# Delta-rule keys used unscaled: the norm and beta folded into the decay, the factors and the values

### What is the reference?

```python
k = l2norm(k)                                  # k * rsqrt(sum(k*k) + eps)
decay = exp(where(tril_incl, gam_i - gam_j, -inf))
kk = einsum('bhnid,bhnjd->bhnij', k, k)
a_mat = where(tril_strict, beta_i * kk * decay, 0)
rhs = [v * beta, k * (beta * exp(gam))]
sol = triangular_solve(eye + a_mat, rhs)       # unit lower triangular
qk = einsum(q, k) * decay;  q_dec = q * exp(gam);  k_dec = k * exp(gam_last - gam)
# scan over chunks: v_new = u - w S;  o = q_dec S + qk v_new;  S = S * g_last + k_dec^T v_new
```

### What does the change do?

The pair's keys are multiplied by themselves (`k_f` times `k_f`) without a scaled and transposed second factor. The factor beta over the squared norm goes into `decay`, and the norm into the values. The buffers `k_b` and `kbT`, two DVE products, eight TensorE transposes and two ACT copies per pair go, and so do the exponential of `gam` and the stage `kbT`. The reciprocal of the squared norm is now taken in `head_keys` from the variance, and ACT's square root, in place, waits for that reciprocal. The multiplication of `decay` on POOL waits for `fac`. The writing of a new `k_f` waits for POOL's `kbg`. The fill is divided anew.

```diff
-        head_v = steps("head_dve", ["hcol", "htot", "inv0", "vark", "rinvk", "fac"] + two("kb", "kd"))
+        head_v = steps("head_dve", ["hcol", "htot", "inv0", "vark", "rinvk", "fac"] + two("kd"))
...
-        FILL_WEIGHT = {"mid": fill((12, 5, 4, 3, 3, 1, 19), (2, 8, 9, 4, 1), (1, 2, 6), (7, 6, 5, 4), (6, 4, 6, 13)),
-                       "last": fill((9, 4, 4, 3, 2, 1, 18), (2, 8, 9, 7, 1), (1, 2, 6), (5, 5, 4, 4), (5, 12, 8, 0))}
+        FILL_WEIGHT = {"mid": fill((6, 7, 3, 3, 3, 21), (2, 9, 9, 4, 2), (2, 2, 6), (7, 6, 5, 4), (6, 4, 6, 13)),
+                       "last": fill((6, 7, 3, 3, 2, 19), (2, 8, 9, 7, 1), (1, 2, 6), (5, 5, 4, 4), (5, 12, 8, 0))}
...
 # POOL
-                    pool.wait_ge(head_v.sem, head_v.after(t, "rinvk"))
-                    nc.gpsimd.tensor_tensor(decay[s][:], decay[s][:], over_free(rinv[:, s, 1, :]), ALU.mult)
+                    pool.wait_ge(head_v.sem, head_v.after(t, "fac"))
+                    nc.gpsimd.tensor_tensor(decay[s][:], decay[s][:], over_free(fac[:, s, 0, :]), ALU.mult)
...
-                    nc.gpsimd.tensor_tensor(kbg_t[s][:], kbT[s][:], q_d[s][:], ALU.mult)
+                    nc.gpsimd.tensor_tensor(kbg_t[s][:], k_f[s][:], q_d[s][:], ALU.mult)
...
 # ACT
             def head_rest(l, i):
-                act.wait_ge(head_v.sem, head_v.after(t, "vark"))
+                act.wait_ge(head_v.sem, head_v.after(t, "rinvk"))
                 nc.scalar.activation(rinv[:, :, 1, :], rinv[:, :, 1, :], ACT.Sqrt)
...
-                evac("kbT", kbT, bz)
...
-                        last = copy(v_b[s][:, c, :], chunks(bx[s])[:, c, :], scale=hcol[:, s, 0, c:c + 1])
+                        last = copy(v_b[s][:, c, :], chunks(bx[s])[:, c, :], scale=rinv[:, s, 1, c:c + 1])
...
 # DVE
             def head_keys(l, i):
-                dve.wait_ge(head_a.sem, head_a.after(t, "sqrtk"))
-                V.reciprocal(rinv[:, :, 1, :], rinv[:, :, 1, :]).then_inc(head_v.step("rinvk"), 1)
+                dve.wait_ge(head_v.sem, head_v.after(t, "vark"))
+                V.reciprocal(k_part[:], rinv[:, :, 1, :]).then_inc(head_v.step("rinvk"), 1)
...
-                tt_(fac[:], hcol[:, :, 0:3, :], rinv...to_broadcast([P, 2, 3, NC]), ALU.mult)
+                tt_(fac[:], hcol[:, :, 0:2, :], k_part...to_broadcast([P, 2, 2, NC]), ALU.mult)
...
-                for s in range(2):
-                    tt_(k_b[s][:], chunks(bx[s]), over_free(fac[:, s, 0, :]), ALU.mult).then_inc(head_v.step(f"kb{s}"), 1)
...
+                        tt_(cols[:, :, 1, :], cols[:, :, 0, :], cols[:, :, 2, :], ALU.mult).then_inc(idx_v.step("bkd"), 1)
...
 # TensorE
                 d.issue(dense_after["start"])
                 for s in range(2):
-                    pe.wait_ge(head_v.sem, head_v.after(t, f"kb{s}"))
                     if i > 0:
                         pe.wait_ge(gdn_v.sem, gdn_v.after(t - 1, f"osc{s}"))
-                    columns(bz[s], k_b[s]).then_inc(gdn_p.step(f"kbT{s}"), 1)
-                d.issue(dense_after["kbT"])
-                for s in range(2):
-                    pe.wait_ge(gdn_a.sem, gdn_a.after(t, f"kbT{s}"))
-                    per_chunk(bz[s], k_f[s], kbT[s]).then_inc(gdn_p.step(f"kk{s}"), 1)
+                    per_chunk(bz[s], k_f[s], k_f[s]).then_inc(gdn_p.step(f"kk{s}"), 1)
```

More of the change, by code:

```diff
@@ L161, in hybrid_trunk @@
         small = sb("small", [16, 32])
-        fac = sb("fac", [2, 3, NC])
+        fac = sb("fac", [2, 2, NC])
+        k_part = sb("k_part", [2, NC])
         rinv = sb("rinv", [2, 2, NC])
@@ L208, in hybrid_trunk @@
         decay = per_head("decay", 5)
-        k_b = per_head("k_b", 6)
+        q_sq = per_head("q_sq", 6)
         k_sq = per_head("k_sq", 7)
@@ L217, in hybrid_trunk @@
         o_s = per_head("o_s", 12)
-        kbT = per_head("kbT", 13)
         o_sq = per_head("o_sq", 13)
@@ L385, in hybrid_trunk @@
                       + [n for t in TOPK_TILES for n in of_group("relu", 0, t)] + ["exp_x", "exp_alog", "exp_b"]
-                      + of_group("relu", 1, 1) + ["ln"] + of_group("relu", 1, 2) + of_group("relu", 1, 3) + ["egam", "ekd", "etot"])
+                      + of_group("relu", 1, 1) + ["ln"] + of_group("relu", 1, 2) + of_group("relu", 1, 3) + ["ekd", "etot"])
         idx_v = steps("idx_dve", ["cosr", "sinr"] + turned("k") + ["w_col", "ab_col"] + turned("0")
@@ L390, in hybrid_trunk @@
                       + ["lnm", "lny", "log1p", "relu", "soft", "g", "b1", "beta"] + of_group("acc", 1, 2) + of_group("acc", 1, 3)
-                      + ["total", "gam", "togo"] + [f"mask{t}" for t in TOPK_TILES] + ["ttz", "tz", "zrow"])
+                      + ["total", "gam", "togo", "bkd"] + [f"mask{t}" for t in TOPK_TILES] + ["ttz", "tz", "zrow"])
         idx_p = steps("idx_pe", ["w_tr"] + [n for g, t in GROUPS for n in of_group("lg", g, t)] + ["cum"])
@@ L394, in hybrid_trunk @@
         front_v = steps("front_dve", ["conv_w"] + [f"{w}{m}" for m in CV for w in ("t0_", "t1_", "t2_", "silu")])
-        STAGES = (["start", "kbT", "kk", "ot", "qk", "qt", "sub", "T0_"]
+        STAGES = (["start", "kk", "ot", "qk", "qt", "sub", "T0_"]
                   + [m for L in LOW for m in (f"P{L}_", f"Y{L}_", f"U{L}_")] + [f"P{LV[-1]}_", "vt", f"U{LV[-1]}_"]
@@ L412, in hybrid_trunk @@
         gdn_p = steps("gdn_pe", [m for st in STAGES if st not in ("start", "ot", "T0_", "kt", "gb") for m in marks(st)])
-        gdn_a = steps("gdn_act", two("kbT", "eg", "ztanh", "sqq") + ["qe"] + [f"P{L}_{r}" for L in QUADS for r in range(P // Q)]
+        gdn_a = steps("gdn_act", two("eg", "ztanh", "sqq") + ["qe"] + [f"P{L}_{r}" for L in QUADS for r in range(P // Q)]
                       + two("tmd", f"P{MID}_") + [f"ttd{r}" for r in reversed(range(P // Q))] + two(f"P{LV[-1]}_") + two("vb", *[f"{w}{c}_" for c in range(NC) for w in ("V", "osq")]) + ["osqrt"])
@@ L553, in head @@
                     pool.wait_ge(head_a.sem, head_a.after(t, f"exp{s}"))
-                    pool.wait_ge(head_v.sem, head_v.after(t, "rinvk"))
-                    nc.gpsimd.tensor_tensor(decay[s][:], decay[s][:], over_free(rinv[:, s, 1, :]), ALU.mult).then_inc(head_g.step(f"dr{s}"), 1)
+                    pool.wait_ge(head_v.sem, head_v.after(t, "fac"))
+                    nc.gpsimd.tensor_tensor(decay[s][:], decay[s][:], over_free(fac[:, s, 0, :]), ALU.mult).then_inc(head_g.step(f"dr{s}"), 1)
             def gdn(l, i, first):
@@ L588, in gdn @@
                     pool.wait_ge(gdn_a.sem, gdn_a.after(t, f"eg{s}"))
-                    nc.gpsimd.tensor_tensor(kbg_t[s][:], kbT[s][:], q_d[s][:], ALU.mult).then_inc(gdn_g.step(f"kbg{s}"), 1)
-                stages("start", "kbT", "kk", "ot", "qk", "qt")
+                    nc.gpsimd.tensor_tensor(kbg_t[s][:], k_f[s][:], q_d[s][:], ALU.mult).then_inc(gdn_g.step(f"kbg{s}"), 1)
+                stages("start", "kk", "ot", "qk", "qt")
                 for s in range(2):
@@ L733, in index @@
                 act.wait_ge(idx_v.sem, idx_v.after(l, "togo"))
-                nc.scalar.activation(cols[:, :, 1, :], cols[:, :, 3, :], ACT.Exp).then_inc(idx_a.step("egam"), 1)
                 nc.scalar.activation(cols[:, :, 2, :], small[:, 11, :].rearrange(by_head, c=NC), ACT.Exp).then_inc(idx_a.step("ekd"), 1)
@@ L827, in gdn @@
                     for c in range(NC):
-                        last = nc.scalar.activation(k_b[s][:, c, :], chunks(by[s])[:, c, :], ACT.Square, accum_out=rinv[:, s, 0, c:c + 1])
+                        last = nc.scalar.activation(q_sq[s][:, c, :], chunks(by[s])[:, c, :], ACT.Square, accum_out=rinv[:, s, 0, c:c + 1])
                     last.then_inc(gdn_a.step(f"sqq{s}"), 1)
@@ L1254, in front @@
                         dve.wait_ge(gdn_p.sem, gdn_p.after(ft - 1, f"{ {'v': 'vt', 'k': 'qk', 'q': 'qt'}[n]}{s}"))
-                        if n == "q":
-                            dve.wait_ge(gdn_g.sem, gdn_g.after(ft - 1, f"qd{s}"))
+                        if n != "v":
+                            dve.wait_ge(gdn_g.sem, gdn_g.after(ft - 1, f"{ {'k': 'kbg', 'q': 'qd'}[n]}{s}"))
                     dst = {"q": q_f, "k": k_f, "v": v_f}[n][s]
@@ L1301, in head_keys @@
                 t = l * PAIRS + i
-                dve.wait_ge(head_a.sem, head_a.after(t, "sqrtk"))
-                V.reciprocal(rinv[:, :, 1, :], rinv[:, :, 1, :]).then_inc(head_v.step("rinvk"), 1)
+                dve.wait_ge(head_v.sem, head_v.after(t, "vark"))
+                V.reciprocal(k_part[:], rinv[:, :, 1, :]).then_inc(head_v.step("rinvk"), 1)
                 dve.wait_ge(head_v.sem, head_v.after(t, "rinvk"))
-                tt_(fac[:], hcol[:, :, 0:3, :], rinv[:, :, 1, :].unsqueeze(2).to_broadcast([P, 2, 3, NC]), ALU.mult).then_inc(head_v.step("fac"), 1)
+                tt_(fac[:], hcol[:, :, 0:2, :], k_part[:].unsqueeze(2).to_broadcast([P, 2, 2, NC]), ALU.mult).then_inc(head_v.step("fac"), 1)
                 dve.wait_ge(head_v.sem, head_v.after(t, "fac"))
-                for s in range(2):
```

(5 more changed lines are left out.)

### What did one profiled run look like?

How to read it: one execution, slowest core, us unless ns; L and a number is a source line. 1 busy time by engine, 2 the same in 40 slices (tenths; PEclk the granted TensorE clock), 3 DMA queues, 4 the chain that set the end, 5 groups by cost and what they waited for, 6 DMA issues and landing times.

```text
span 2225.2 us, 35580 instructions
## 1 busy us (share of the span) xinstructions
PE 2190.8 (98%) x14164; PEld 1794.9 (81%) x14164; DVE 1147.2 (52%) x2171; ACT 1012.7 (46%) x2301; POOL 1079.1 (48%) x792
## 2 busy tenths in 40 slices
PE   8999999999999999999999999999999999999998
PEld 6778887888888888888877788878888888888886
DVE  7678885444442444440187778844445334444302
ACT  6556665555522433332365556655554233333222
POOL 4455545333355555554445366533334455555542
PEclk9999999999999999999999999999999999999999
DMA  4212212222233333333322212222222333333332
GB/s 155 72 54 61 65 53 59 76 76 76 72 97 98 92 98 96 99 95 99 86 80 75 59 56 59 60 58 76 76 76 77 99 96 94 96 99 95 99 95 90
DMA packets 98949, 183.39 MB, mean 82 GB/s; under 512 B 11105, under 2 KB 11361, under 8 KB 98785
## 3 DMA queue, kind: packets, MB, share of 16 engines
q1 hardware_dynamic: 98784, 181.12, 28.1%
HBM read 178.98 MB, written 2.10 MB: 81 GB/s over the span
## 4 chain that ended last, share of the span: by engine, by line
PE 92%; DVE 4%; ACT 3%; POOL 1%; issue 1%; DMA 0%; DVEq 0%; SPq 0%; POOLq 0%; ACTq 0%
PE bank L1626 89%; PE bank L1702 1%; ACT w_hi L640 1%; PE bank L2014 1%; DVE ob_lo L1066 1%; DVE conv_acc L1069 1%; POOL mt_even L581 0%; PE bank L1696 0%; DVE left L1280 0%; ACT decay L779 0%; DVE normalised L1069 0%; DVE rq L1066 0%; POOL w_lo L543 0%; DMA residual<-x_t 0%; POOL decay L555 0%
## 5 line engine op out<-in xcount | busy, mean ns | idle before, releaser
L543 POOL TENSOR_TENSOR w_lo<-w_raw,w_hi 128x512 fp32r<-128x512 f32 x668 | 928.1, 1411 | 1053.0 <-ACT w_hi L640 1052.9
L1626 PE MATMUL bank<-xn_hi,w_hi 128*128 128x512 f32 x1840 | 739.0, 402 | 4.8 <-DVE conv_acc L1069 4.0
L1626 PE MATMUL bank<-xn_hi,w_lo 128*128 128x512 f32 x1840 | 737.9, 401 | 0.0
L1626 PE MATMUL bank<-xn_lo,w_hi 128*128 128x512 f32 x1840 | 732.1, 398 | 0.0
L640 ACT ACTIVATE w_hi<-w_raw 128x512 fp32r<-128x512 f32 x668 | 384.9, 623 | 655.2 <-PE bank L1626 650.0
L1626 PEld LDWEIGHTS bank<-xn_hi,w_hi 128*128 128x128 f32 x1840 | 346.2, 188 | 81.0 <-DVE conv_acc L1069 7.7
L1626 PEld LDWEIGHTS bank<-xn_hi,w_lo 128*128 128x128 f32 x1840 | 346.2, 188 | 72.2 <-issue 5.8
L1626 PEld LDWEIGHTS bank<-xn_lo,w_hi 128*128 128x128 f32 x1840 | 346.2, 188 | 70.1 <-issue 1.9
L1066 DVE TENSOR_TENSOR residual<-residual,bank 128x512 f32<-128x512 f32 x32 | 22.0, 686 | 252.8 <-PE bank L1626 252.4
L1626 PE MATMUL bank<-mid_hi,w_hi 128*128 128x512 f32 x352 | 136.9, 389 | 0.0
L1626 PE MATMUL bank<-mid_lo,w_hi 128*128 128x512 f32 x352 | 136.9, 389 | 0.0
(11 more groups left out here) (276 smaller groups left out, 3325.4 us busy)
## 6 DMA issues: line engine op xcount, KB each, us to landing
w_raw<-w_tiles SPq DMA_DIRECT2D x668, 256.0 KB, 2.6
residual<-x_t SPq DMA_DIRECT2D x4, 512.0 KB, 6.4
out_t<-normalised SPq DMA_DIRECT2D x8, 256.0 KB, 2.2
rope<-rope SPq DMA_DIRECT2D x2, 512.0 KB, 6.4
mats<-mats SPq DMA_DIRECT2D x1, 448.0 KB, 3.4
vecs_all<-vecs SPq DMA_DIRECT2D x1, 129.0 KB, 8.2
mats<-mats SPq DMA_DIRECT2D x1, 128.0 KB, 7.5
vecs_all<-vecs SPq DMA_DIRECT2D x1, 4.0 KB, 1.7
```

The source lines that it names most:

```text
L543: nc.gpsimd.tensor_tensor(w_lo[j][:], w_raw[j][:], w_hi[j][:].bitcast(F32), ALU.subtract).then_inc(s_lo, 1)
L1626: return nc.tensor.matmul(out, lhsT, rhs, start=start, stop=stop)
```

### How long did it take before?

| what | value |
|---|---|
| time, median of 3 runs | 2226.51 us (2226.42 to 2228.28) |
| span of the profiled execution | 2225.2 us |
| PE busy | 2190.8 us (98%) |
| DVE, ACT, POOL busy | 1147.2, 1012.7, 1079.1 us |
| chain that ended last, by engine | PE 92%, DVE 4%, ACT 3%, POOL 1% |
| granted TensorE clock | 9 tenths or more in each of the 40 slices |
| PE, transposes of `k_b` | 64 in the kernel, 8 per pair |
| DVE `k_b` product, median of 16 | 686 ns |
| ACT `kbT` copy, median of 16 | 597 ns |
| PE waited for DVE `packed_rows` | 1.0 us in 2 waits, the longest 0.5 us |
| PE waited for DVE `o_s` | 2.3 us in 4 waits, the longest 1.0 us |

### What was expected?

TensorE, busy 98% of the span, was taken to bound the kernel. Six pairs gain 6.5 us, the two pairs 0 lose 5.7 us: about 1 us faster, 2225.5 us, range 2220.5 to 2230 us.

### What happened to the run time?

Change in run time: +0.32%.

The changed kernel takes 2234.18 us, median of 6 runs (2232.59 to 2235.03), against 2226.47 us for the kernel before, timed beside it (2226.06 to 2228.28, 6 runs): a ratio of 1.0032, 95% interval 1.0023 to 1.0042. It is slower by 7.7 us. The profiled executions have spans of 2232.3 us and 2225.2 us.

A forecast was written before the change was run, and what follows sets the result against it.

The forecast's parts named there:

- The gain of the transposes: Eight transposes leave TensorE's queue in each pair: about 0.85 us saved per pair, 6.8 us over eight pairs.
- Pair 0: Square root waits for the reciprocal behind three convolution steps; rows 1.5 us later, 1.4 us of products moved: 2.9 us lost, twice.
- Pairs 1 and 2: At `sub`, TensorE comes 2.2 us earlier in a mid pair and DVE's rows about 1.8 us earlier, so both meet.
- The last pair: Two fewer dense products ahead of `sub`, and the pair loses a short wait besides.
- The forecast's 6.5 us of gain: Sum over the six pairs other than pair 0, in both layers: about 6.5 us faster.
- The other side: Mid pairs' rows come only 1 us earlier, held by DVE's top-k and POOL; four more 0.8 us waits, 2229 us.

The follow-up runs named there:

- the one with the late root: The kernel before, with ACT's square root in pair 0 also waiting for the third convolution step: 2233.60 us, ratio 1.0023.

### Why was the prediction wrong?

The forecast was 2225.5 us (2220.5 to 2230), about 1 us faster; the change is 7.7 us slower, 2234.2 us. Slower by over 0.2% had a chance of 0.12.

**The main cause of the outcome.** The change saves TensorE eight transposes per pair, but it also puts 22 instead of 28 dense products ahead of the stage `sub`, at which TensorE waits for DVE's `packed_rows` ("the rows"). This new division of the fill costs 0.36% or 8 us: with the old division put back alone, the changed kernel took 2228.35 us, 0.9996 of the kernel before, instead of 1.0032. It does so in two ways: in the first pair of each layer (pair 0) the products no longer cover the wait for the rows, and in pairs 1 and 2 they shift the order in which POOL works. A second cause, worth 0.12% or 2.7 us (up to 4.5 us by the medians), is that in the first pair of each layer ACT's square root now waits for a reciprocal that DVE issues behind three convolution steps: with that reciprocal moved ahead alone the ratio was 1.0020. With the old division and the early reciprocal together the kernel took 2224.86 us, 0.9984 of the kernel before, so what is left of the change is a gain.

**The gain of the transposes: right in kind.** Forecast was 0.85 us per pair. With both causes mended TensorE reaches the products for the outputs (`mats,o_s`) of pairs 1 and 2 earlier by 0.9 to 1.1 us per pair, and the whole gain is 3.9 us (0.16%), not 6.8. In pair 0 TensorE waits for the rows in any case, so the transposes save nothing there. And behind `sub` TensorE has 1.9 us more of idle time for which the profile shows no releaser; by the end of pair 2 the gain of that pair was gone again (0.0 us in one layer, 1.5 us lost in the other). Since a kernel with the old program in these pairs also varied by 0.3 to 0.8 us there, part of this can be chance.

**Pair 0: right mechanism, the size too small.** The forecast was a loss of 2.9 us per layer: rows 1.5 us late and 1.4 us of products moved behind them. ACT's square root was 1.5 us late as forecast (11.3 us behind the pair's first products for the gates instead of 9.8). The rows were only 1.0 us late, since POOL's two `w_lo` products on the way took 2.52 us instead of 2.97 at their new place. What the sum lacked is the clock: TensorE stood 3.8 us, in layer 0 the granted clock fell to 0.50 meanwhile (in layer 1 a microsecond behind the wait), and the following dense products started 0.43 instead of 0.23 us apart. From the stage `sub` to the next delta-rule product it took 8.9 us instead of 5.9 us in layer 0 and 7.9 instead of 5.9 us in layer 1, of which two added dense products are 0.5 us; 2.5 and 1.5 us are left for the clock. Pair 0 lost 3.8 and 4.2 us (8.1 us in all before rounding) instead of 5.7. The terms are 1.0 us (rows), 1.4 us (moved products) and 2.5 or 1.5 us (clock), 4.9 and 3.9 us; other idle time in the pair shrank by 0.8 us in layer 0 and grew by 0.2 us in layer 1. A wait was entered into the sum by its own length only, and that is the step that failed here.

**Pairs 1 and 2: the step that failed most.** The forecast had DVE's rows and TensorE meet at the stage `sub`, with 0.85 us gained in each pair. They did about meet: the rows came 1.8 us earlier in pair 2 of layer 0, counted from the gates' products (1.8 was forecast), and the waits there were 0.3 us or less. But the gain came to 0.3 us in four pairs instead of 3.4, since the forecast looked at one waiting place only, and put POOL's order of work at nothing. With 22 instead of 28 products ahead of `sub`, the end of the first tile moved into a later stage, and with it the place in POOL's program where the next two `w_lo` halves are made; they now stand behind `q_d`, which takes POOL 2.5 us, and TensorE waited 0.9 us for them four times. With POOL's order alone put back, these 3.6 us of waits were gone, the four pairs were 3.8 us shorter than before (3.4 was forecast), and the ratio fell from 1.0032 to 1.0020. The diff has no line on this; it follows from the number of products per tile (24) and the weights.

**The last pair.** The forecast's 6.5 us of gain have about 3.1 us for the last pairs of the two layers; they gained 1.5 and 0.4 us. One dense product fewer stands ahead of `sub` there (34 instead of 35 stand between the gates' products and `sub`), not two as the forecast had it. What else is missing wasn't followed up.

**The other side.** The forecast's strongest way to a slower time was that DVE's rows come 1 us earlier only. That wasn't it: they came 1.8 us earlier. The range ended at 2230 since neither the half clock (2.5 and 1.5 us) nor POOL's order (3.6 us) was in it.

**What isn't settled.** How the 8 us of the fill divide is known only roughly: with the old division in pair 0 alone the ratio was 1.0017, which puts 3.3 us there (4.6 us by the medians) and leaves 4.7 us (3.5 us) to the others; the waits for `w_lo` are 3.6 us, and putting back POOL's order was worth 2.7 us (3.3 us). The intervals are 0.1% (2 us) wide to each side, and the change and these kernels were not timed beside each other, only each beside the kernel before. The change has more parts, such as the wait of a new `k_f` for POOL's `kbg`; what they cost was not measured apart.

### What carries over to other kernels?

When filler work is moved, follow every place that its count decides, also the order of other engines' programs that is derived from it, and not only the wait that it was meant to cover. A square root or a similar small step that comes to wait for another engine inherits the whole queue ahead of that engine's step; look at what stands in front of it in each place where it is issued, the first turn of a loop apart. And price a TensorE wait of some microseconds with the slow clock behind it, not by its length alone: here waits of 3.8 us brought 2.5 and 1.5 us on top.

### What did the hardware show that was not expected?

Whether the granted clock fell at a wait of TensorE in pair 0 went with the length of the wait, but not sharply. At 0.5 us and up to 1.6 us (the kernel before, the one with both causes mended, the one with the late root) it stayed at 1.00 all six times; at 2.3 to 2.6 us (old division of the fill, in all pairs or in pair 0 alone, and early reciprocal) it fell in four of six; at 3.8 us (the changed kernel, and the one with POOL's order put back) in four of four. In three of the profiled executions it also fell for about 3 us with no wait over 1 us near, in stretches with small matmuls (at 141, 360 and 1466 us in one, near 357 us in the two others), where the profiled execution of the changed kernel, with the same program there, kept it. What sets it off there stays open.

A DVE operation on 128x8 elements, which takes 0.17 us elsewhere, took 1.25 us at 98.07 in the kernel before and at 99.56 in the one after, each while POOL's `w_lo` ran, and ended just with it. In all eight profiled executions it is so in both pairs 0, and in the kernels before and after POOL is idle at the other six places, where it takes 0.17 us. In the changed kernel it lies on the chain to the late root. The Trainium skill, "SBUF — State Buffer", section "Who interferes with whom", says that a DVE instruction in one of its two-port modes waits until a GpSimd instruction that was issued first is done with the ports that they share; the trace agrees in time, but no run here kept POOL idle at that place.
